# Two groups of work trade places in the software pipeline of the RWKV-7 scan, on TensorE, ScalarE and VectorE

## The chip, the core and the metric

The kernel runs on one core of a Trainium2 chip. The metric is the device time of one execution in microseconds. Lower is better.

## The reference

The program is a two-layer decoder trunk for 512 positions of width 1024: an RWKV-7 time mix, a mixture of experts, a block of sparse attention, a second mixture of experts, and a norm. The change touches only the recurrence inside the time mix, where each of 16 heads carries a 64 x 64 state along the sequence:

```python
def step(state, inp):
    r_t, w_t, k_t, v_t, a_t, b_t = inp
    sa = jnp.einsum('bhij,bhj->bhi', state, a_t)
    state = (state * w_t[:, :, None, :] + sa[..., None] * b_t[:, :, None, :]
             + v_t[..., None] * k_t[:, :, None, :])
    return state, jnp.einsum('bhij,bhj->bhi', state, r_t)
```

## The kernel before

The kernel has no scheduler: for each engine the order of its instructions is written out by hand, and semaphores tie the engines together. `X.wait_ge(sem, v)` stops engine X until the semaphore has reached v; `.then_inc(sem, 1)` raises it when the instruction has finished.

The recurrence is computed in chunks of C = 64 positions. Two heads share the 128 partitions, so 512 positions and 16 heads make 8 chunks times NP = 8 pairs of heads, PACKS = 64 packs. Pack n is pair n % 8 in chunk n // 8. Packs of one pair need each other's state, so pack n reads what pack n - 8 left.

A pack goes through six groups on TensorE (PE), and behind each stands an eviction out of its PSUM bank:

- **tr(n)**: three transposes of b, k and v into `p_tr` and two products into `p_late` (line 1518 and the two behind it). ScalarE copies `p_tr`, 384 columns, into `bkv_s` (line 678, semaphore `ev_tr`); VectorE multiplies `p_late` with masks into `ak_t` and `rbk` (lines 1006 and 1008, semaphore `ev_late`).
- **rh(n)**: two products into `p_rh`, one with the state, one with `ak_t` and `bkv_s` (lines 1571 and 1572). ScalarE copies it (line 709, `ev_rh`).
- **u(n)**: one product with `x_e` and the copy of rh (line 1528). VectorE copies it (line 1016, `ev_u`).
- **w(n)** and **u2(n)**: small 32 x 32 products with the inverse (lines 1537 and 1545), evicted by ScalarE (lines 685 and 686) and VectorE (lines 1022 and 1023).
- **y(n) and s(n)**: three products for the output and two for the state's update (lines 1555 to 1559). ScalarE copies y (line 702) and scales the old state (line 697); VectorE writes the new state (line 1030, `ev_s`).

GpSimd goes ahead of all: it expands b, k, v and a for the pack after the next (line 473) into `bkv_e`, which has two slots, and prepares `x_e` (line 510).

The loop runs over `tick` from 0 to 69. In one turn each engine works on several packs: tr on pack tick, rh on tick - 1, u on tick - 2, w on tick - 3, u2 on tick - 4, y and s on tick - 5. Before the change PE's turn is tr, u, w, u2, y and s, rh. ScalarE's is tr, w, scaled state, y, rh. VectorE's is tr, u, u2, s. The instructions of an engine stand in its program in that order.

All matmuls pass through the helper at line 1372, so most of PE's work carries this line; the transposes of the loop alone have line 1518, which makes them the mark of a turn in the trace.

Of the kernel before, what the change touches and what calls it, by code (L numbers as in the profile page):

```python
# [6 lines left out]
ALU = mybir.AluOpType  # L7
ACT = mybir.ActivationFunctionType
AX = mybir.AxisListType

P = 128
# [6 lines left out]
C = 64  # L18
NC = T // C
NP = 8  # L20
PACKS = NC * NP
# [59 lines left out]
def spread(ap, axis, n):  # L81

    ap = ap.unsqueeze(axis)
    return ap.broadcast_to([*ap.shape[:axis], n, *ap.shape[axis + 1:]])


def decoder_program(nc, d, out):
    stack = ExitStack()
    with stack:
# [36 lines left out]
        ident = cst("ident")  # L126
# [8 lines left out]
        r_T, a_T, b_T, k_T, v_T, g_T, l_T = (region(i).rearrange("p (m t) -> p m t", m=NP) for i in range(5, 12))  # L135
        ra_T = arena[:, 5 * U:7 * U].rearrange("p (w m t) -> p w m t", w=2, m=NP)
# [33 lines left out]
        bkv_e = stage(2, 384)  # L170
        a_e = stage(4, 128)
        x_e = stage(4, 128)
        ak_t = stage(4, 128)
        rbk = stage(8, 128)
        bkv_s = stage(8, 384)
        rhs_s = stage(2, 128)
# [4 lines left out]
        p_rh, p_u, p_w, p_u2 = bank[0][:, 0:128], bank[1][:, 0:128], bank[2][:, 0:64], bank[3][:, 0:64]  # L181
# [367 lines left out]
        def _(act):  # L549
# [119 lines left out]
                    r_out(m + 5)  # L669

            for tick in range(PACKS + 6):
                n = tick
                if n < PACKS:
                    act.wait_ge(sem("pe_tr"), n + 1)
                    if n >= 8:
                        act.wait_ge(sem("pe_s"), n - 7)
                        act.wait_ge(sem("ev_tr"), n - 7)
                    nc.scalar.activation(bkv_s[:, n % 8, :], p_tr, ACT.Copy).then_inc(sem("ev_tr"), 1)  # L678
                n = tick - 3
                if 0 <= n < PACKS:  # L680
                    act.wait_ge(sem("pe_w"), n + 1)
                    if n >= 2:
                        act.wait_ge(sem("pe_u2"), n - 1)
                        act.wait_ge(sem("ev_w"), n - 1)
                    nc.scalar.activation(w_s[32:64, n % 2, :], p_w[32:64, :], ACT.Copy)
                    nc.scalar.activation(w_s[96:128, n % 2, :], p_w[96:128, :], ACT.Copy).then_inc(sem("ev_w"), 1)
                n = tick - 4
                if 0 <= n < PACKS:
                    m, c = n % NP, n // NP
                    if c == 0:  # L690
                        act.wait_ge(sem("state_zero"), 1)
                    else:
                        act.wait_ge(sem("ev_s"), n - NP + 1)
                    if n >= 2:
                        act.wait_ge(sem("ev_s"), n - 1)
                        act.wait_ge(sem("s_decayed"), n - 1)
                    nc.scalar.activation(s_dec[:, n % 2, :], state[:, m, :], ACT.Copy,
                                         scale=chunk_decay[:, m, c:c + 1]).then_inc(sem("s_decayed"), 1)
                n = tick - 5
                if 0 <= n < PACKS:  # L700
                    act.wait_ge(sem("pe_y"), n + 1)
                    nc.scalar.activation(y_T[:, n % NP, (n // NP) * C:(n // NP) * C + C], p_y, ACT.Copy).then_inc(sem("ev_y"), 1)
                n = tick - 1
                if 0 <= n < PACKS:
                    act.wait_ge(sem("pe_rh"), n + 1)
                    if n >= 2:
                        act.wait_ge(sem("pe_u"), n - 1)
                        act.wait_ge(sem("ev_rh"), n - 1)
                    nc.scalar.activation(rhs_s[:, n % 2, :], p_rh, ACT.Copy).then_inc(sem("ev_rh"), 1)

            for m in range(NP):
                act.wait_ge(sem("y_centered"), m + 1)
# [110 lines left out]
            for tick in range(len(UNITS) + 4):  # L823
                n = tick - 2
# [7 lines left out]
                n = tick  # L832
# [22 lines left out]
        def _(dve):  # L855
# [139 lines left out]

            up64 = cst("upper64").rearrange("p (a t) -> p a t", a=2)
            for tick in range(PACKS + 6):
                n = tick
                if n < PACKS:
                    dve.wait_ge(sem("pe_tr"), n + 1)  # L1000
                    if n >= 4:
                        dve.wait_ge(sem("pe_rh"), n - 3)
                        dve.wait_ge(sem("ev_late"), n - 3)
                    if n >= 8:
                        dve.wait_ge(sem("pe_y"), n - 7)
                    nc.vector.tensor_tensor(ak_t[:, n % 4, :].rearrange("p (a t) -> p a t", a=2),
                                            spread(p_late[:, 128:192], 1, 2), up64, ALU.mult)
                    nc.vector.tensor_tensor(rbk[:, n % 8, :], p_late[:, 0:128], cst("upper_incl"),
                                            ALU.mult).then_inc(sem("ev_late"), 1)
                n = tick - 2  # L1010
                if 0 <= n < PACKS:
                    dve.wait_ge(sem("pe_u"), n + 1)
                    if n >= 4:
                        dve.wait_ge(sem("pe_s"), n - 3)
                        dve.wait_ge(sem("ev_u2"), n - 3)
                    nc.vector.tensor_copy(u_s[:, n % 4, :], p_u).then_inc(sem("ev_u"), 1)
                n = tick - 4
                if 0 <= n < PACKS:
                    dve.wait_ge(sem("pe_u2"), n + 1)
                    dve.wait_ge(sem("ev_u"), n + 1)  # L1020
                    u = u_s[:, n % 4, :]
                    nc.vector.tensor_tensor(u[32:64, 0:64], p_u2[32:64, :], u[32:64, 0:64], ALU.add)
                    nc.vector.tensor_tensor(u[96:128, 64:128], p_u2[96:128, :], u[96:128, 64:128],
                                            ALU.add).then_inc(sem("ev_u2"), 1)
                n = tick - 5
                if 0 <= n < PACKS:
                    m, c = n % NP, n // NP
                    dve.wait_ge(sem("pe_s"), n + 1)
                    dve.wait_ge(sem("s_decayed"), n + 1)
                    nc.vector.scalar_tensor_tensor(state[:, m, :], p_s, chunk_decay[:, m, c:c + 1],  # L1030
                                                   s_dec[:, n % 2, :], ALU.mult, ALU.add).then_inc(sem("ev_s"), 1)

            dve.wait_ge(sem("ev_s"), PACKS)
            dve.wait_ge(sem("ev_y"), PACKS)
# [335 lines left out]
        def _(pe):  # L1370
            def mm(dst, lhsT, rhs, start=True, stop=True):
                return nc.tensor.matmul(dst, lhsT, rhs, start=start, stop=stop)  # L1372
# [132 lines left out]
            pe.wait_ge(sem("bonus_ev"), NP)  # L1505
            pe.wait_ge(sem("operands_pool"), NP)
            for tick in range(PACKS + 6):
                n = tick
                if n < PACKS:
                    m, c = n % NP, n // NP  # L1510
                    pe.wait_ge(sem("ex_late"), n + 1)
                    if n:
                        pe.wait_ge(sem("ev_tr"), n)
                        pe.wait_ge(sem("ev_late"), n)
                    e = bkv_e[:, n % 2, :]
                    cs = slice(c * C, c * C + C)
                    for i in range(3):
                        nc.tensor.transpose(p_tr[:, P * i:P * i + P], e[:, P * i:P * i + P], ident)  # L1518
                    mm(p_late[:, 0:64], e[:, 0:128], r_T[:, m, cs])
                    mm(p_late[:, 64:192].rearrange("p (w t) -> p w t", w=2), e[:, 128:256],  # L1520
                       ra_T[:, :, m, cs]).then_inc(sem("pe_tr"), 1)
                n = tick - 2
                if 0 <= n < PACKS:
                    pe.wait_ge(sem("ev_rh"), n + 1)
# [23 lines left out]
                if 0 <= n < PACKS:  # L1548
# [8 lines left out]
                    mm(p_y, s8[:, 256:384], rbk[:, n % 8, 64:128], False, True).then_inc(sem("pe_y"), 1)  # L1557
                    mm(p_s, s8[:, 0:128], u_s[:, n % 4, :], True, False)
                    mm(p_s, s8[:, 128:256], s8[:, 256:384], False, True).then_inc(sem("pe_s"), 1)
                n = tick - 1  # L1560
                if 0 <= n < PACKS:
                    m, c = n % NP, n // NP
                    pe.wait_ge(sem("ev_tr"), n + 1)
                    pe.wait_ge(sem("ev_late"), n + 1)
                    if c:
                        pe.wait_ge(sem("ev_s"), n - NP + 1)
                    else:
                        pe.wait_ge(sem("state_zero"), 1)
                    if n:
                        pe.wait_ge(sem("ev_rh"), n)  # L1570
                    mm(p_rh, a_e[:, n % 4, :], state[:, m, :], True, False)
                    mm(p_rh, ak_t[:, n % 4, :], bkv_s[:, n % 8, 256:384], False, True).then_inc(sem("pe_rh"), 1)

            pe.wait_ge(sem("ev_y"), PACKS)
            pe.wait_ge(sem("ev_s"), PACKS)
# [390 lines left out]
```

## Time and profile before

| | before |
|---|---|
| median of 3 runs | 2144.1 us (2143.94 to 2144.53) |
| profiled execution, its own time | 2144.1 us |
| span of the profiled execution | 2142.1 us |
| mean granted TensorE clock | 0.957 |
| PE busy | 1938.5 us, 90% |
| the loop (first to last start of line 1518) | 329.8 to 515.2 us |

PE's busy time is that of its matmuls; PEld are the weight loads, which overlap them. A clock of 1.00 is the full granted clock of 2.4 GHz, 0.50 is 1.2 GHz. In a row, the entry in brackets is the idle time of the engine ahead of the work, and who ended it.

### The profile page before, as it was taken

What the parts mean: (1) busy time and instruction counts of PE and PEld (TensorE: products, weight loads), DVE (VectorE), ACT (ScalarE), POOL (GpSimd) and SP (SyncE); (2) the same over time, 40 slices, a digit from 0 to 9 for tenths busy, and PEclk for the clock granted to TensorE, in tenths of its full rate; (3) what the DMA queues carried; (4) which work ended last, traced back from release to release, by engine and by line L of the source; (5) the groups of instructions that cost most, each with busy time, mean ns of one, the idle gap of its engine ahead of it and who ended that gap; (6) DMA issues with size and microseconds to landing.
All of it is one profiled execution on the core that took longest, in us unless ns stands there. A gap on an engine that the chain in (4) does not pass through costs nothing.

```text
span 2142.1 us, 27449 instructions
## 1 busy us (share of the span) xinstructions
PE 1938.5 (90%) x10860; PEld 1075.7 (50%) x10860; DVE 700.1 (33%) x1545; ACT 433.7 (20%) x1094; POOL 191.5 (9%) x377
## 2 busy tenths in 40 slices
PE   6999969999879999999994999999989999999993
PEld 2344427998355444444442476666455444444441
DVE  5306784444843111111113304466223111111113
ACT  2314014665110000000002001466210000000001
POOL 0002017663000000000001000011000000000001
PEclk9999978999989999999996999999989999999996
DMA  9281320000174999999995612000254999999994
GB/s 274 41 165 52 98 79 1 2 2 2 57 341 202 418 431 427 426 424 431 427 375 194 186 40 79 11 31 21 118 220 176 416 423 428 428 430 428 426 415 143
DMA packets 71750, 497.47 MB, mean 232 GB/s; under 512 B 25796, under 2 KB 30404, under 8 KB 54470
## 3 DMA queue, kind: packets, MB, share of 16 engines
q1 hardware_dynamic: 56982, 465.20, 53.4%
q10 hardware_dynamic: 12336, 22.09, 4.2%
q0 software_dynamic: 2304, 8.39, 1.1%
q8 instruction: 90, 1.47, 0.3%
q14 instruction: 38, 0.31, 0.0%
HBM read 460.46 MB, written 34.14 MB: 231 GB/s over the span
## 4 chain that ended last, share of the span: by engine, by line
PE 82%; DVE 11%; issue 3%; DMA 2%; ACT 2%; POOL 1%; ACTq 0%; SPq 0%; DVEq 0%; POOLq 0%
PE bank L1372 77%; DVE arena L976 2%; PE bank L1838 2%; DVE arena L1175 1%; DVE arena L979 1%; PE bank L1518 1%; PE bank L1638 1%; DVE arena L1332 1%; PE bank L1380 1%; DMA arena<-y_rows,ints 1%; POOL arena L527 0%; DVE arena L964 0%; DVE arena L987 0%; DMA arena<-gram 0%; DVE arena L864 0%
## 5 line engine op out<-in xcount | busy, mean ns | idle before, releaser
L1372 PE MATMUL bank<-arena 128*64 128x512 f32 (+11 forms) x9336 | 1740.5, 424 | 67.9 <-DVE arena L1175 44.4
L1372 PEld LDWEIGHTS bank<-arena 128*128 128x128 f32 (+5 forms) x9336 | 911.1, 164 | 833.2 <-issue 723.5
L736 ACT ACTIVATE arena<-bank 128x512 f32<-128x512 f32 x64 | 38.2, 597 | 824.4 <-PE bank L1372 824.4
L1113 DVE TENSOR_TENSOR arena<-bank,vec 128x512 f32<-128x512 f32 x64 | 44.3, 692 | 346.3 <-PE bank L1372 346.3
L1167 DVE TENSOR_TENSOR arena<-arena,bank 128x256 f32<-128x256 f32 x64 | 27.0, 421 | 338.0 <-ACT arena L732 338.0
L527 POOL DMA_INDIRECT arena<-y_rows,ints x16 | 18.1, 1133 | 1234.1 <-DMA y_rows<-arena 1229.8
L473 POOL TENSOR_TENSOR arena<-arena,const 128x128 f32<-128x128 f32 x256 | 97.6, 414 | 63.9 <-PE bank L1372 62.7
L1372 PE MATMUL bank<-arena,const 128*128 128x512 f32 (+5 forms) x96 | 44.9, 616 | 36.8 <-DVE arena L987 21.1
L839 ACT ACTIVATE arena<-arena,small 128x128 f32<-128x128 f32 (+3 forms) x128 | 70.4, 552 | 25.1 <-DVE small L1332 25.1
L1175 DVE COPY arena<-bank 128x256 f32<-128x256 f32 x64 | 26.9, 420 | 145.7 <-PE bank L1638 145.7
L1332 DVE CUSTOM_DVE_ANT_0 arena<-bank,arena 128x128 f32<-128x128 f32 (+3 forms) x128 | 57.4, 486 | 30.9 <-PE bank L1372 30.9
L1838 PE MATMUL bank<-const,arena 128*128 128x128 f32 x320 | 48.5, 282 | 10.4 <-DVE arena L1343 10.4
L1838 PEld LDWEIGHTS bank<-const,arena 128*128 128x128 f32 x320 | 33.8, 141 | 39.1 <-issue 26.3
L551 ACT ACTIVATE arena<-arena 128x1024 f32<-128x1024 f32 x20 | 21.1, 1054 | 154.1 <-DVE arena L1061 59.4
L1372 PE MATMUL bank<-state,arena 128*128 128x128 f32 (+1 forms) x256 | 47.5, 316 | 1.9 <-DVE arena L887 1.9
L1372 PEld LDWEIGHTS bank<-arena,const 128*128 128x128 f32 (+1 forms) x96 | 17.6, 236 | 62.5 <-issue 28.1
L732 ACT ACTIVATE arena<-bank 128x256 f32<-128x256 f32 x64 | 24.6, 384 | 119.0 <-issue 79.4
L1380 PE MATMUL bank<-const,arena 128*128 128x128 f32 x96 | 20.3, 381 | 25.6 <-DVE arena L864 25.5
L1372 PEld LDWEIGHTS bank<-state,arena 128*128 128x128 f32 x256 | 41.7, 234 | 2.5 <-issue 2.3
L976 DVE TENSOR_TENSOR arena<-arena 128x8 f32<-128x8 f32 (+29 forms) x30 | 41.0, 1366 | 1.0
L543 POOL TENSOR_TENSOR arena<-arena 128x512 f32<-128x512 f32 x16 | 20.3, 1272 | 233.4 <-DVE arena L1359 233.4
L678 ACT ACTIVATE arena<-bank 128x384 f32<-128x384 f32 x64 | 31.4, 491 | 41.5 <-PE bank L1372 41.5
(206 smaller groups left out, 1092.6 us busy)
## 6 DMA issues: line engine op xcount, KB each, us to landing
arena<-m_w SPq DMA_DIRECT2D x64, 4096.0 KB, 21.2
arena<-m_w SPq DMA_DIRECT2D x64, 2048.0 KB, 13.7
y_rows<-arena ACTq DMA_DIRECT2D x128, 128.0 KB, 9.6
y_rows<-arena SPq DMA_DIRECT2D x2, 3840.0 KB, 41.4
arena<-kv_w SPq DMA_DIRECT2D x3, 2048.0 KB, 12.9
rev_bias<-arena ACTq DMA_DIRECT2D x1, 5120.0 KB, 55.7
arena<-a_wk SPq DMA_DIRECT2D x8, 512.0 KB, 15.8
arena<-a_wv SPq DMA_DIRECT2D x8, 512.0 KB, 3.8
```

Of the source, the lines that this page charges most:

```text
L473: nc_op = nc.gpsimd.tensor_tensor(dst.rearrange("p (a t) -> p a t", a=2), spread(src[:, m, c * C:c * C + C], 1, 2), mask, ALU.mult)
L678: nc.scalar.activation(bkv_s[:, n % 8, :], p_tr, ACT.Copy).then_inc(sem("ev_tr"), 1)
L736: nc.scalar.activation(yb[:, n % 2, :], bank[6 + n % 2][:, :], ACT.Copy).then_inc(sem("yb_ready"), 1)
L839: last = nc.scalar.activation(probs[:, n % 3, a, 0:P * (j + 1)], probs[:, n % 3, a, 0:P * (j + 1)], ACT.Exp, scale=-1.0, bias=low[:, n % 3 ...
L976: nc.vector.tensor_tensor(terms, solve[:, :, 0:i, 0:i], spread(solve[:, :, 0:i, i], 2, i), ALU.mult).then_inc(sem("solved"), 1)
L1113: nc.vector.tensor_tensor(xgT[:, p % 2, 4 * q:4 * q + 4, :], bank[2 + q][:, :].rearrange("p (k t) -> p k t", k=4), spread(v8(f"m_ln{l}")[: ...
L1167: nc.vector.tensor_tensor(gated[:, n % 2, :], silu_h[:, n % 2, :], bank[4 + n % 2][:, 256:512], ALU.mult).then_inc(sem("gated_ready"), 1)
L1175: nc.vector.tensor_copy(hT[:, n % 2, :, :, :], bank[n % 2][:, 0:256].rearrange("p (i q t) -> p i q t", i=2, q=2)).then_inc(sem("h_ready"), 1)
L1332: last = nc.vector.tensor_tensor_reduce(out=probs[:, n % 3, a, 0:P * (j + 1)], in0=bank[2 * (n % 2) + a][:, 0:P * (j + 1)], in1=bias_h[:, ...
L1372: return nc.tensor.matmul(dst, lhsT, rhs, start=start, stop=stop)
L1380: last = nc.tensor.transpose(bank[k][:, P * j:P * j + P], xn[:, j, P * k:P * k + P], ident)
L1838: last = nc.tensor.transpose(bank[4 + a][:, P * s:P * s + P], probs[:, n % 3, a, P * s:P * s + P], ident)
```

## The change

On three engines two groups trade places in the turn. On PE, tr(tick) moves from the start of the turn to its end and rh(tick - 1) from the end to the start. On ScalarE the two evictions of these groups do the same. On VectorE the eviction of tr moves from the start to the end. Every instruction and every wait keeps its form, its tile and its count; the packs that each group works on in a turn stay as they were. GpSimd and the DMA queues are not touched.

```diff
 @block.tensor
             for tick in range(PACKS + 6):
-                n = tick
-                if n < PACKS:
+                n = tick - 1
+                if 0 <= n < PACKS:
                     m, c = n % NP, n // NP
-                    pe.wait_ge(sem("ex_late"), n + 1)
+                    pe.wait_ge(sem("ev_tr"), n + 1)
+                    pe.wait_ge(sem("ev_late"), n + 1)
+                    if c:
+                        pe.wait_ge(sem("ev_s"), n - NP + 1)
+                    else:
+                        pe.wait_ge(sem("state_zero"), 1)
                     if n:
-                        pe.wait_ge(sem("ev_tr"), n)
-                        pe.wait_ge(sem("ev_late"), n)
-                    e = bkv_e[:, n % 2, :]
-                    cs = slice(c * C, c * C + C)
-                    for i in range(3):
-                        nc.tensor.transpose(p_tr[:, P * i:P * i + P], e[:, P * i:P * i + P], ident)
-                    mm(p_late[:, 0:64], e[:, 0:128], r_T[:, m, cs])
-                    mm(p_late[:, 64:192].rearrange("p (w t) -> p w t", w=2), e[:, 128:256],
-                       ra_T[:, :, m, cs]).then_inc(sem("pe_tr"), 1)
+                        pe.wait_ge(sem("ev_rh"), n)
+                    mm(p_rh, a_e[:, n % 4, :], state[:, m, :], True, False)
+                    mm(p_rh, ak_t[:, n % 4, :], bkv_s[:, n % 8, 256:384], False, True).then_inc(sem("pe_rh"), 1)
                 n = tick - 2
...
                     mm(p_s, s8[:, 128:256], s8[:, 256:384], False, True).then_inc(sem("pe_s"), 1)
-                n = tick - 1
-                if 0 <= n < PACKS:
...
+                n = tick
+                if n < PACKS:
...
 @block.scalar
             for tick in range(PACKS + 6):
-                n = tick
-                if n < PACKS:
-                    act.wait_ge(sem("pe_tr"), n + 1)
-                    if n >= 8:
-                        act.wait_ge(sem("pe_s"), n - 7)
-                        act.wait_ge(sem("ev_tr"), n - 7)
-                    nc.scalar.activation(bkv_s[:, n % 8, :], p_tr, ACT.Copy).then_inc(sem("ev_tr"), 1)
+                n = tick - 1
+                if 0 <= n < PACKS:
+                    act.wait_ge(sem("pe_rh"), n + 1)
+                    if n >= 2:
+                        act.wait_ge(sem("pe_u"), n - 1)
+                        act.wait_ge(sem("ev_rh"), n - 1)
+                    nc.scalar.activation(rhs_s[:, n % 2, :], p_rh, ACT.Copy).then_inc(sem("ev_rh"), 1)
...
```

Where "..." stands, the group is the same text as the one shown in its other place. VectorE's eviction of tr (seven lines from `dve.wait_ge(sem("pe_tr"), n + 1)` to the multiplication into `rbk`) moves from the first to the last group of its turn in the same way.

The order on PE in the steady loop, before. The row with `state,arena` 128x128 opens rh, line 1518 opens tr, the next 128x128 that waits for `ev_rh` is u, the four 32x64 rows are w and u2, the rest is y and s:

```order
L1372 MATMUL bank<-state,arena 128x128 [waits ev_s,ev_rh,ev_late,ev_tr]
L1372 MATMUL bank<-arena 128x128
L1518 MATMUL bank<-const,arena 128x128 [waits ev_late,ev_tr,ex_late]
L1518 MATMUL bank<-const,arena 128x128 x2
L1372 MATMUL bank<-arena 128x64
L1372 MATMUL bank<-arena 128x128
L1372 MATMUL bank<-arena 128x128 [waits ev_u,ex_x,ev_rh]
L1372 MATMUL bank<-arena 32x64 [waits ev_w,ev_u]
```

And now (the transposes have line 1569 in the changed kernel):

```order
L1569 MATMUL bank<-const,arena 128x128 [waits ev_late,ev_tr,ex_late]
L1569 MATMUL bank<-const,arena 128x128 x2
L1372 MATMUL bank<-arena 128x64
L1372 MATMUL bank<-arena 128x128
L1372 MATMUL bank<-state,arena 128x128 [waits ev_s,ev_rh,ev_late,ev_tr]
L1372 MATMUL bank<-arena 128x128
L1372 MATMUL bank<-arena 128x128 [waits ev_u,ex_x,ev_rh]
L1372 MATMUL bank<-arena 32x64 [waits ev_w,ev_u]
```

Before, rh(n - 1) stands ahead of tr(n + 1), and u(n - 1) behind both; now tr(n) is directly ahead of rh(n), with u(n - 1) behind.

The first turns of the loop on PE, before, with tr(0), tr(1), rh(0) and the start of tr(2):

```order
L1518 MATMUL bank<-const,arena 128x128 [waits ex_late,operands_pool,bonus_ev]
L1518 MATMUL bank<-const,arena 128x128 x2
L1372 MATMUL bank<-arena 128x64
L1372 MATMUL bank<-arena 128x128
L1518 MATMUL bank<-const,arena 128x128 [waits ev_late,ev_tr,ex_late]
L1518 MATMUL bank<-const,arena 128x128 x2
L1372 MATMUL bank<-arena 128x64
L1372 MATMUL bank<-arena 128x128
L1372 MATMUL bank<-state,arena 128x128 [waits state_zero,ev_late,ev_tr]
L1372 MATMUL bank<-arena 128x128
L1518 MATMUL bank<-const,arena 128x128 [waits ev_late,ev_tr,ex_late]
```

And now, with tr(0), rh(0) and tr(1), rh(1):

```order
L1569 MATMUL bank<-const,arena 128x128 [waits ex_late,operands_pool,bonus_ev]
L1569 MATMUL bank<-const,arena 128x128 x2
L1372 MATMUL bank<-arena 128x64
L1372 MATMUL bank<-arena 128x128
L1372 MATMUL bank<-state,arena 128x128 [waits state_zero,ev_late,ev_tr]
L1372 MATMUL bank<-arena 128x128
L1569 MATMUL bank<-const,arena 128x128 [waits ev_late,ev_tr,ex_late]
L1569 MATMUL bank<-const,arena 128x128 x2
L1372 MATMUL bank<-arena 128x64
L1372 MATMUL bank<-arena 128x128
L1372 MATMUL bank<-state,arena 128x128 [waits state_zero,ev_rh,ev_late,ev_tr]
L1372 MATMUL bank<-arena 128x128
```

The second group of the program was tr(1), which waits for the evictions of tr(0); now it is rh(0), which waits for the same.

On VectorE, a turn of the steady loop before (tr's masks, u, u2, state):

```order
L1006 TENSOR_TENSOR arena<-bank,const 128x128 [waits ev_late,pe_y,pe_rh,pe_tr]
L1008 TENSOR_TENSOR arena<-bank,const 128x128
L1016 COPY arena<-bank 128x128 [waits ev_u2,pe_s,pe_u]
L1022 TENSOR_TENSOR arena<-bank,arena 32x64 [waits ev_u,pe_u2]
L1023 TENSOR_TENSOR arena<-bank,arena 32x64
L1030 SCALAR_TENSOR_TENSOR state<-bank,small,arena 128x128 [waits s_decayed,pe_s]
```

And now, under the changed kernel's line numbers:

```order
L1004 COPY arena<-bank 128x128 [waits ev_u2,pe_s,pe_u]
L1010 TENSOR_TENSOR arena<-bank,arena 32x64 [waits ev_u,pe_u2]
L1011 TENSOR_TENSOR arena<-bank,arena 32x64
L1018 SCALAR_TENSOR_TENSOR state<-bank,small,arena 128x128 [waits s_decayed,pe_s]
L1028 TENSOR_TENSOR arena<-bank,const 128x128 [waits ev_late,pe_y,pe_rh,pe_tr]
L1030 TENSOR_TENSOR arena<-bank,const 128x128
```

The masks of tr stand behind the state update of the same turn.

## Rows read from the trace of the kernel before

**Rows 1.** The page: busy time of PE; the chain's shares by engine.
```profile
PE 1938.5 (90%) x10860; PEld 1075.7 (50%) x10860; DVE 700.1 (33%) x1545; ACT 433.7 (20%) x1094; POOL 191.5 (9%) x377
...
PE 82%; DVE 11%; issue 3%; DMA 2%; ACT 2%; POOL 1%; ACTq 0%; SPq 0%; DVEq 0%; POOLq 0%
```

**Rows 2.** Stretches: from:to, length, busy us (instructions), clock, DMA share, GB/s.
```profile
316.00:326.00 10.00, 8.50 (x9) 2.00 (x8) 9.86 (x14) 3.69 (x7) 7.23 (x5) 0.50 0.36 147
329.80:336.30 6.50, 5.78 (x26) 5.46 (x27) 0.98 (x4) 1.26 (x3) 5.54 (x15) 0.50 0.00 1
336.40:345.00 8.60, 8.60 (x84) 7.70 (x83) 4.03 (x18) 5.44 (x18) 7.46 (x20) 1.00 0.00 0
345.00:515.00 170.00, 170.00 (x1761) 157.98 (x1760) 84.53 (x342) 103.83 (x341) 106.72 (x281) 1.00 0.01 2
517.00:529.00 12.00, 10.13 (x96) 8.55 (x95) 4.26 (x16) 5.15 (x19) 0.00 (x0) 1.00 0.01 1
623.50:629.50 6.00, 6.00 (x43) 6.00 (x42) 0.00 (x0) 0.00 (x0) 0.00 (x0) 0.75 0.97 412
```

**Rows 3.** Single lines: count, duration ns min/median/max, first and last start.
```profile
L1518 PE MATMUL bank<-const,arena x192: 272/273/447, 329.8 to 515.2; 128*128 128x128 f32 x192
L678 ACT ACTIVATE arena<-bank x64: 491/491/492, 331.6 to 516.0; 128x384 f32<-128x384 f32 x64
L1008 DVE TENSOR_TENSOR arena<-bank,const x64: 280/281/281, 331.8 to 516.2; 128x128 f32<-128x128 f32 x64
```

**Rows 4.** Timeline of one turn: start, duration, engine, line, [idle before <- who].
```profile
400.54 0.39 PE L1372 MATMUL bank<-state,arena 128*128 128x128 f32 x2
...
400.99 0.49 PE L1518 MATMUL bank<-const,arena 128*128 128x128 f32 x3
...
401.31 1.08 PE L1372 MATMUL bank<-arena 128*128 128x64 f32 x14
401.96 0.49 ACT L678 ACTIVATE arena<-bank 128x384 f32<-128x384 f32 x1 [0.50 <-PE bank L1372]
401.96 0.29 DVE L1006 TENSOR_TENSOR arena<-bank,const 128x128 f32<-128x128 f32 x1 [0.87 <-PE bank L1372]
402.01 1.53 POOL L473 TENSOR_TENSOR arena<-arena,const 128x128 f32<-128x128 f32 x4 [1.10 <-PE bank L1372]
402.17 0.28 DVE L1008 TENSOR_TENSOR arena<-bank,const 128x128 f32<-128x128 f32 x1
...
403.37 0.22 ACT L702 ACTIVATE arena<-bank 128x64 f32<-128x64 f32 x1
...
403.74 0.35 DVE L1030 SCALAR_TENSOR_TENSOR state<-bank,small,arena 128x128 f32<-128x128 f32 x1 [0.60 <-PE bank L1372]
...
403.99 0.49 PE L1518 MATMUL bank<-const,arena 128*128 128x128 f32 x3
```

**Rows 5.** Timeline of the first turns, PE, then VectorE.
```profile
329.84 0.87 PE L1518 MATMUL bank<-const,arena 128*128 128x128 f32 x3 [2.57 <-POOL arena L473]
...
332.24 0.87 PE L1518 MATMUL bank<-const,arena 128*128 128x128 f32 x3 [0.67 <-DVE arena L1008]
...
334.64 0.45 PE L1518 MATMUL bank<-const,arena 128*128 128x128 f32 x1
...
331.82 0.28 DVE L1008 TENSOR_TENSOR arena<-bank,const 128x128 f32<-128x128 f32 x1
```

**Rows 6.** Timeline of the loop's end: PE, ScalarE, then PE's second wait.
```profile
517.54 0.39 PE L1372 MATMUL bank<-state,arena 128*128 128x128 f32 x2
517.76 0.39 PE L1372 MATMUL bank<-arena 128*128 128x128 f32 x2
518.52 0.68 PE L1372 MATMUL bank<-arena 128*128 128x128 f32 x6 [0.37 <-ACT arena L709]
...
518.19 0.28 ACT L709 ACTIVATE arena<-bank 128x128 f32<-128x128 f32 x1 [0.59 <-PE bank L1372]
...
521.37 0.49 PE L1372 MATMUL bank<-arena 128*128 128x128 f32 x2 [0.37 <-ACT arena L709]
```

More of the change, by code:

```diff
@@ L702, in _ @@
                     nc.scalar.activation(y_T[:, n % NP, (n // NP) * C:(n // NP) * C + C], p_y, ACT.Copy).then_inc(sem("ev_y"), 1)
-                n = tick - 1
-                if 0 <= n < PACKS:
[L705 to L709, printed above, removed]
+                n = tick
+                if n < PACKS:
+                    act.wait_ge(sem("pe_tr"), n + 1)
+                    if n >= 8:
+                        act.wait_ge(sem("pe_s"), n - 7)
+                        act.wait_ge(sem("ev_tr"), n - 7)
+                    nc.scalar.activation(bkv_s[:, n % 8, :], p_tr, ACT.Copy).then_inc(sem("ev_tr"), 1)
             for m in range(NP):
@@ L997, in _ @@
             for tick in range(PACKS + 6):
-                n = tick
-                if n < PACKS:
[L1000 to L1009, printed above, removed]
                 n = tick - 2
@@ L1031, in _ @@
                                                    s_dec[:, n % 2, :], ALU.mult, ALU.add).then_inc(sem("ev_s"), 1)
+                n = tick
+                if n < PACKS:
+                    dve.wait_ge(sem("pe_tr"), n + 1)
+                    if n >= 4:
+                        dve.wait_ge(sem("pe_rh"), n - 3)
+                        dve.wait_ge(sem("ev_late"), n - 3)
+                    if n >= 8:
+                        dve.wait_ge(sem("pe_y"), n - 7)
+                    nc.vector.tensor_tensor(ak_t[:, n % 4, :].rearrange("p (a t) -> p a t", a=2),
+                                            spread(p_late[:, 128:192], 1, 2), up64, ALU.mult)
+                    nc.vector.tensor_tensor(rbk[:, n % 8, :], p_late[:, 0:128], cst("upper_incl"),
+                                            ALU.mult).then_inc(sem("ev_late"), 1)
             dve.wait_ge(sem("ev_s"), PACKS)
@@ L1559, in _ @@
                     mm(p_s, s8[:, 128:256], s8[:, 256:384], False, True).then_inc(sem("pe_s"), 1)
-                n = tick - 1
-                if 0 <= n < PACKS:
+                n = tick
+                if n < PACKS:
                     m, c = n % NP, n // NP
[L1563 to L1568, printed above, removed]
-                    if n:
-                        pe.wait_ge(sem("ev_rh"), n)
-                    mm(p_rh, a_e[:, n % 4, :], state[:, m, :], True, False)
-                    mm(p_rh, ak_t[:, n % 4, :], bkv_s[:, n % 8, 256:384], False, True).then_inc(sem("pe_rh"), 1)
+                    pe.wait_ge(sem("ex_late"), n + 1)
+                    if n:
+                        pe.wait_ge(sem("ev_tr"), n)
+                        pe.wait_ge(sem("ev_late"), n)
+                    e = bkv_e[:, n % 2, :]
+                    cs = slice(c * C, c * C + C)
+                    for i in range(3):
+                        nc.tensor.transpose(p_tr[:, P * i:P * i + P], e[:, P * i:P * i + P], ident)
+                    mm(p_late[:, 0:64], e[:, 0:128], r_T[:, m, cs])
+                    mm(p_late[:, 64:192].rearrange("p (w t) -> p w t", w=2), e[:, 128:256],
+                       ra_T[:, :, m, cs]).then_inc(sem("pe_tr"), 1)
             pe.wait_ge(sem("ev_y"), PACKS)
```

2 lines of the change are left out of this document (removed).

## The prediction, as it stood before the result

> **What bounds the kernel now.** I read the page first, then the stretches, then one turn of the loop, then its first and its last turns. On the page PE is busy for 90% of the span and makes 82% of the chain that ended last [rows 1], so the question is what PE does while the edited loop runs. The stretches answer it: between 345 and 515 us PE is busy for 170.00 of 170.00 us at clock 1.00, while VectorE is busy for half of that, ScalarE for 61%, GpSimd for 63% and the DMA engines for 1% [rows 2]. So the loop is bound by PE alone, with not one gap, and no transfer runs beside it behind which a longer loop could hide. The transposes' line runs 64 times (192 instructions in threes) from 329.8 to 515.2 us [rows 3], and in the steady part it starts at 400.99 and again at 403.99 [rows 4]: a turn takes 3.00 us.
>
> In that turn the reader should see who waits for whom. The groups that read the results of the transposes and of the "late" products (ScalarE's copy of 384 columns, VectorE's two masks) start at 401.96, after idle times of 0.50 and 0.87 us that PE ends [rows 4]. PE never waits for them, because the rh product that needs them is issued a whole group of matmuls later. Their time costs nothing today.
>
> **The change, part by part.** No instruction is added, removed or made longer. PE's order in a turn was tr(n), u(n-2), w(n-3), u2(n-4), y and s(n-5), rh(n-1); now rh(n-1) opens the turn and tr(n) closes it. Seen around the loop, tr(n) is now directly followed by rh(n), which waits for ev_tr(n) and ev_late(n), the evictions of just what tr(n) wrote. Before, u, w, u2, y, s and rh(n-1) and also tr(n+1) stood between them. ScalarE and VectorE are turned in the same way, so each evicts tr(n) last in its turn.
>
> *The wait on PE.* One such wait, at clock 1.00, is worked out from the trace. The evictions of tr start at 401.96; ScalarE needs 0.49, VectorE's second mask ends at 402.17 + 0.28 = 402.45 [rows 4], and both durations are the same in all 64 turns [rows 3], so both end at 402.45. The matmuls before a release end 0.04 before the eviction starts (517.76 + 0.39 = 518.15, eviction 518.19 [rows 6]), so tr ends at 401.92. In an unbroken stream the next matmul starts 0.17 before the end of the one before it (517.54 + 0.39 against 517.76 [rows 6]), so without a wait PE would have gone on at 401.75. With the wait it goes on when the release arrives. Two rows give the way back to PE. In the first turn PE waits for the very same line of VectorE: it ends at 331.82 + 0.28 = 332.10 and PE starts at 332.24, 0.14 later [rows 5]. At the end of the loop PE waits for one eviction of ScalarE: 518.19 + 0.28 = 518.47, start 518.52, 0.05 later [rows 6]. After a wait the first pair of matmuls takes 0.49 where it takes 0.39 in the stream [rows 6], 0.10 more. So a wait costs 402.45 + 0.14 + 0.10 - 401.75 = 0.94 us by the first and 0.85 by the second. I take 0.92, near the first, since it is the same pair of releasers; the ends are 0.85 and 0.94.
>
> *How often.* 64 values of n have a tr followed by its rh. Before, one turn already had this wait: tr(1) behind tr(0), where PE idles 0.67 us [rows 5]; in the new order that place is rh(0) behind tr(0). So 63 waits are new: 63 x 0.92 = +58.0 us (53.6 to 59.2).
>
> The Trainium skill, in "TensorE: Matmul & The Clock Gate", section "Step-by-step: what each phase is for", says that PE's queue may pull a weight load ahead of matmuls in flight. If it also pulled rh's weights past the wait, the 0.10 of the first pair would be hidden and the term would be 63 x 0.82 = 51.7 and the time 2198 us, a relative of rival 2. The pair of 0.49 at 521.37 [rows 6] does not bear it out, since its weights had long been there to be loaded.
>
> *What goes away.* At the end of the loop no tr stands between rh and u any more, and PE waits for rh's eviction in two turns, 0.37 us idle at 518.52 and at 521.37 [rows 6]. In the new order w, u2, y and s stand between rh(62) or rh(63) and its u, so both go. Each costs 518.52 - (518.15 - 0.17) + 0.10 = 0.64, so -1.3 us. Inside the loop the eviction of rh had tr as its cover and now has the rest of the turn: no gap there before, none after.
>
> *What could be late next.* On ScalarE the tr eviction now queues behind the y copy, which in this turn ran from 403.37 to 403.59; on VectorE behind the state update, 403.74 to 404.09 [rows 4]. The s matmuls end 0.04 before that update starts, at 403.70, and tr takes from 400.99 to 401.92, 0.93 us, of which its first instruction overlaps by 0.17; so tr ends 0.76 after s, at 404.46 in these numbers, 0.37 after VectorE is free. Neither engine makes it later. GpSimd's expansions for two turns ahead start at 402.01, just behind tr, and take 1.53 [rows 4]; with a longer turn they have more room. The state product reads the update of eight packs back, made at least two turns earlier. Cost of all these: nothing.
>
> *The clock.* Before, the loop starts at clock 0.50 and has it until 336.3; from 336.4 on it has 1.00 [rows 2]. The level matters: two turns at the beginning take 2.40 us each (329.84, 332.24, 334.64 [rows 5]), and tr and rh together take 2.40 at 0.50 against about 1.2 at 1.00 (400.54 to 401.75 [rows 4]). PE had run without a gap from 332.24 when the clock rose (of its 0.72 us of idle time in 329.8 to 336.3 [rows 2] 0.67 stand at 332.24 [rows 5]), whereas from 316 to 326 it was busy 8.50 of 10.00 us, with gaps, and stayed at 0.50 [rows 2]. The new first turns have a gap of about 0.7 us each, with 2.4 us of work between in the first two, more as u and w join; they last 3.1 to 4.1 us at clock 0.50. So the fifth begins near 345; there u2, and in the sixth y and s, have joined, and the stretches without a gap are 3.3 and then over 5 us long. So I expect the rise some 7 to 14 us later than before. About three quarters of that time is PE work at half speed, whose half is lost: 10 x 0.75 / 2 = +3.8 us, with 0 and 6 as ends; I take 3.5. Once at 1.00 I expect it to stay: from 517 to 529 PE was busy for 10.13 of 12.00 us, and the clock stayed 1.00 [rows 2]. In the new turn PE idles about 0.7 of 3.92 us, the same share.
>
> **Sum.** 58.0 - 1.3 + 3.5 = +60.2 us. The profiled execution took 2144.1 us around a span of 2142.1, which is also the median of the three runs, so the forecast is 2144.1 + 60.2 = 2204 us, 2.8% slower. The steady turn should take 3.92 us. The ends of the terms give 2144.1 + 53.6 - 1.3 + 0 = 2196 and 2144.1 + 59.2 - 1.3 + 6 = 2208; the phases behind the loop begin at other moments of the clock's changes, which I allow 3 us on either side.
>
> **Rivals.**
> 1. *The clock does not settle.* The turn keeps a gap in each, and the clock stays or falls to 0.50. For it: the stretch 316 to 326, and 623.5 to 629.5, where PE was busy the whole 6.00 us and yet had only 0.75 on the mean [rows 2], so that a busy PE is no promise. Against it: 517 to 529. Price: each turn has 3.00 us of PE work more, so 58 turns at 0.50 are +174, 2378 us; half of them 2291; a late rise of 20 us more is +8, 2212. The same page of the Trainium skill, section "A second HAM failure mode: psum-queue depth-cycling", warns that a PE with many micro-idles between groups of matmuls can swing between the two levels. By that rule the time would be near the 2291; the 12 us at 517 do not follow it.
> 2. *Shorter waits.* The release reaches PE as fast as in rows 6 and the first pair is covered: 0.75 a turn, 63 x 0.75 = 47.3, so 2144.1 + 47.3 - 1.3 + 3.5 = 2194 us (the 0.85 of the lower end, less the 0.10). For it the 0.05 at 518.52, against it the 0.14 at 332.24 and the 0.49 at 521.37.
> 3. *Not slower.* The one mechanism is that PE's wait is filled: a matmul whose inputs are ready is run in the gap. It decides at the point where 0.84 us of wait is covered; the matmuls behind rh(n), u(n-1) and the rest, have all their inputs and make 3.00 - 1.21 = 1.8 us, more than enough. Then only the two waits at the end go: 2142.8 us. Against it: in the rows at 332.24 and 518.52 PE stands idle until the release, with ready work behind the waiting one, so it takes its matmuls in their order.
> 4. *The change does not do what it says.* The order listed for PE shows rh behind its own tr, so this is left without a chance.
>
> **How the numbers follow.** Forecast as summed 0.82; rival 1 0.10, most of it a late rise or a partial loss; rival 2 0.05; rival 3 0.03. The range reaches from rival 2's number to rival 1's late rise with the 3 us for the phases behind and a little more: 2194 to 2217. About 0.2% (4.3 us) is what a measurement of this kernel can tell from no change. Slower by more: everything but rival 3, 0.97. Rival 3's 1.3 us is within 0.2%, 0.02; with the 3 us of the phases behind on the good side it would be faster, 0.01.
>
> **What would show it.** Right: the distance of the transposes' starts 3.90 to 3.94 us; on PE an idle time of 0.6 to 0.7 us before the product that reads the state, ended by VectorE's second mask or ScalarE's copy, 64 times; busy share of PE in the loop about 83%; the two waits for the copy of rh at the end gone; clock 1.00 reached between 343 and 350 us. Wrong: a turn of 3.0 us, a wait ended by GpSimd or by the state update, stretches at clock 0.50 inside the steady loop, or an end of the loop that moves by 60 us while the program's end does not.

## The result, and the profile after

The changed kernel takes 2200.1 us (median of 4 runs, 2197.18 to 2215.65) against 2144.0 us (2141.41 to 2144.53): the ratio over all the runs is 1.0279, with a 95% interval of 1.023 to 1.0327 (the two medians alone give 1.026). It is slower, by 56.1 us. The forecast was 2204 us, 2.8% slower.

| | before | after |
|---|---|---|
| profiled execution, its own time | 2144.1 us | 2202.1 us |
| span | 2142.1 us | 2200.1 us |
| mean granted TensorE clock | 0.957 | 0.954 |
| PE busy | 1938.5 us, 90% | 1958.9 us, 89% |
| first transpose of the loop to first product behind the loop | 329.84 to 529.62, 199.8 us | 330.34 to 589.48, 259.1 us |

The page of after, in the two lines that answer to [rows 1]:

```profile
PE 1958.9 (89%) x10860; PEld 1085.4 (49%) x10860; DVE 705.7 (32%) x1545; ACT 433.7 (20%) x1094; POOL 190.6 (9%) x377
...
PE 81%; DVE 11%; ACT 3%; issue 3%; DMA 2%; POOL 1%; ACTq 0%; SPq 0%; DVEq 0%; POOLq 0%
```

The page alone would nearly hide the change: the same counts of instructions, one point less of PE's share, and ScalarE's part of the chain up from 2% to 3%. The stretches and one turn show it. Three stretches of after's loop, with the columns of [rows 2]:

```profile
330.00:354.00 24.00, 20.52 (x100) 17.99 (x100) 4.86 (x19) 6.17 (x19) 11.53 (x31) 0.50 0.00 0
354.00:365.00 11.00, 9.12 (x90) 7.99 (x89) 4.39 (x17) 5.49 (x18) 5.68 (x15) 1.00 0.01 2
365.00:570.00 205.00, 171.72 (x1648) 151.91 (x1646) 83.82 (x319) 96.85 (x318) 100.37 (x265) 1.00 0.01 2
```

Where PE was busy for 170.00 of 170.00 us [rows 2], it is now busy for 171.72 of 205.00, 84%. No other engine has become the bound: each of them is busy for a smaller share than before. One turn of after, the timeline of all engines, with the columns of [rows 4] (line 709 is now the copy of tr with 384 columns, lines 1028 and 1030 are VectorE's masks, line 1569 the transposes):

```profile
449.86 0.49 PE L1569 MATMUL bank<-const,arena 128*128 128x128 f32 x3
...
450.18 0.61 PE L1372 MATMUL bank<-arena 128*128 128x64 f32 x4
450.83 0.49 ACT L709 ACTIVATE arena<-bank 128x384 f32<-128x384 f32 x1 [0.97 <-PE bank L1372]
...
451.04 0.28 DVE L1030 TENSOR_TENSOR arena<-bank,const 128x128 f32<-128x128 f32 x1
451.39 0.30 PEld L1372 LDWEIGHTS bank<-state,arena 128*128 128x128 f32 x2 [0.79 <-ACT arena L709]
451.42 0.46 PE L1372 MATMUL bank<-state,arena 128*128 128x128 f32 x2 [0.63 <-ACT arena L709]
...
453.72 0.49 PE L1569 MATMUL bank<-const,arena 128*128 128x128 f32 x3
```

The turn takes 453.72 - 449.86 = 3.86 us where it took 3.00 [rows 4]. The reader should see the same evictions as before, with the same durations, but now PE's next group comes behind them: tr ends at 450.79, both engines end at 451.32 (450.83 + 0.49, and 451.04 + 0.28), and only then rh begins, with 0.63 us of idle time that was not there before. The waits of PE over the whole of after's loop count it (us in total, times, longest):

```profile
PE bank L1372 <- ACT arena L709: 40.2, 64, 0.6
```

### The profile page after: what moved, and what is told of

Read it like the earlier page. It is cut to its first block, busy times and chain, and to the rows that moved or that the text cites. A ratio compares the mean times of both kernels' runs of the same rounds, so it can differ in the third digit from the quotient of the medians.

```text
span 2200.1 us, 27449 instructions
## 1 busy us (share of the span) xinstructions
PE 1958.9 (89%) x10860; PEld 1085.4 (49%) x10860; DVE 705.7 (32%) x1545; ACT 433.7 (20%) x1094; POOL 190.6 (9%) x377
## 4 chain that ended last, share of the span: by engine, by line
PE 81%; DVE 11%; ACT 3%; issue 3%; DMA 2%; POOL 1%; ACTq 0%; SPq 0%; DVEq 0%; POOLq 0%
PE bank L1372 76%; DVE arena L976 2%; PE bank L1838 2%; ACT arena L709 1%; DVE arena L1175 1%; DVE arena L979 1%; PE bank L1569 1%; PE bank L1638 1%; DVE arena L1332 1%; PE bank L1380 1%; DMA arena<-y_rows,ints 1%; DVE arena L964 0%; DVE arena L1211 0%; DVE arena L987 0%; DMA arena<-gram 0%
## 5 line engine op out<-in xcount | busy, mean ns | idle before, releaser
L1372 PE MATMUL bank<-state,arena 128*128 128x128 f32 (+1 forms) x256 | 52.8, 337 | 42.1 <-ACT arena L709 40.2
L1004 DVE COPY arena<-bank 128x128 f32<-128x128 f32 x64 | 18.7, 292 | 68.7 <-PE bank L1372 68.7
```

## Experiments

The theory at this point: PE runs its groups in their order, so what a turn costs is decided by how much PE work stands between tr(n) and rh(n), against the time of tr's evictions. Rivals: that the evictions' new place on ScalarE and VectorE (last in the turn, behind the y copy and the state update) is what costs; and that a good part of the loss is the clock, which [rows 2] showed at 0.50 for the first 6.5 us only.

### More work between tr and rh

Two kernels with tr last on all engines, as in the change, but with rh moved back. In the first rh stands behind u, w and u2 (on ScalarE its copy stands behind w):

```diff
 @block.tensor, the order of the groups in a turn
-    tr(tick), u, w, u2, y and s, rh(tick - 1)
+    u, w, u2, rh(tick - 1), y and s, tr(tick)
```

> The changed kernel with rh moved behind u, w and u2, so that these three stand between tr(n) and rh(n) on PE (ScalarE's copy of rh goes behind its copies of w). Wait theory: from the last matmul of tr to the first behind u, w and u2 there are 0.67 us in a stream, the release needs 0.90, so 0.2 to 0.25 us of wait is left: turn 3.20 to 3.25 us, program about 2160 us. Rival (any gap in the turn and the place of the evictions at its end cost, not the distance): the turn stays at 3.8 us or more, 2195 to 2200 us.

Measured: 2154.1 us (2150.52 to 2157.07), ratio 1.0057 (1.0041 to 1.0074), with 3.20 us from one rh to the next. The turn is the expected one; the time is 6 us below the expected 2160. From one rh to the next, the timeline of PE:

```profile
448.12 0.46 PE L1372 MATMUL bank<-state,arena 128*128 128x128 f32 x2 [0.16 <-ACT arena L709]
449.76 0.49 PE L1569 MATMUL bank<-const,arena 128*128 128x128 f32 x3
...
451.32 0.46 PE L1372 MATMUL bank<-state,arena 128*128 128x128 f32 x2 [0.16 <-ACT arena L709]
```

The same wait, ended by the same line, with 0.16 us of it left over: u, w and u2 cover the rest. In the second kernel rh stands behind y and s too:

```diff
 @block.tensor, the order of the groups in a turn
-    tr(tick), u, w, u2, y and s, rh(tick - 1)
+    u, w, u2, y and s, rh(tick - 1), tr(tick)
 @block.scalar, @block.vector
-    tr(tick) first
+    tr(tick) last
```

> The changed kernel with rh moved behind y and s, directly ahead of the transposes of the next pack; tr and its evictions stay last in the turn on all three engines. All other groups stand between tr(n) and rh(n) again. Wait theory: no wait in the steady turn, 3.00 us; a few waits of 0.2 to 0.9 us in the first five turns and the two at the end as in the kernel before, clock 1.00 a little later; program 2145 to 2149 us. Rival (the evictions of tr at the end of the turn are what costs): turn near 3.86 us and 2195 us or more.

Measured: 2141.56 us (10 runs) against 2143.16 (15 runs), ratio 0.9998 (0.9988 to 1.0008). A stretch of its loop, columns as in [rows 2], and the turn:

```profile
345.00:515.00 170.00, 170.00 (x1756) 158.15 (x1756) 83.78 (x339) 103.08 (x340) 107.53 (x285) 1.00 0.01 2
...
448.20 0.49 PE L1569 MATMUL bank<-const,arena 128*128 128x128 f32 x3
...
451.20 0.49 PE L1569 MATMUL bank<-const,arena 128*128 128x128 f32 x3
```

With the evictions of tr in the very place that the change gives them, PE is again busy for all of 170 us and the turn is 3.00. The first rival falls: what costs is that rh stands directly behind tr, not the place of the evictions. The time came out 3 us below the lower end of the expected 2145 to 2149, and no different from before.

### The other half: PE's new order with the old evictions

```diff
 @block.tensor only
-    tr(tick), u, w, u2, y and s, rh(tick - 1)
+    rh(tick - 1), u, w, u2, y and s, tr(tick)
```

> The new order on PE alone; ScalarE and VectorE keep the order of the kernel before. Wait theory (PE waits because rh(n) stands directly behind tr(n), and the wait is as long as the evictions between them take): ScalarE now has the copy of tr(n), then w, the scaled state and y, and only then rh(n-1), for whose copy rh(n) on PE waits too. That is 0.49 + 0.43 + 0.40 + 0.22 + 0.28 = 1.82 us of copies and their gaps in place of 0.49, so the turn is 5.1 to 5.3 us in place of 3.86, and the program 2280 to 2295 us. Rival (the loss comes from ScalarE and VectorE, which now evict tr last in their turn): undoing their half gives the turn back to between 3.00 and 3.86 us, 2144 to 2200 us.

Measured: 2414.3 us (2413.03 and 2415.5), ratio 1.1267. The expected size was missed by 119 to 134 us. The timeline of PE, then ScalarE, in two turns (here line 678 is the copy of tr, line 709 that of rh), and the loop with three short stretches of it:

```profile
421.93 0.85 PE L1569 MATMUL bank<-const,arena 128*128 128x128 f32 x3
...
425.62 0.77 PE L1372 MATMUL bank<-state,arena 128*128 128x128 f32 x2 [1.98 <-ACT arena L709]
...
429.83 0.85 PE L1569 MATMUL bank<-const,arena 128*128 128x128 f32 x3
...
433.51 0.77 PE L1372 MATMUL bank<-state,arena 128*128 128x128 f32 x2 [1.98 <-ACT arena L709]
...
431.56 0.49 ACT L678 ACTIVATE arena<-bank 128x384 f32<-128x384 f32 x1 [6.09 <-PE bank L1372]
...
433.09 0.27 ACT L709 ACTIVATE arena<-bank 128x128 f32<-128x128 f32 x1
...
330.00:780.00 450.00, 329.15 (x1890) 295.45 (x1891) 89.57 (x363) 103.96 (x362) 119.57 (x317) 0.62 0.00 1
416.50:419.50 3.00, 1.02 (x9) 0.75 (x7) 1.49 (x6) 1.71 (x6) 1.89 (x5) 1.00 0.00 0
420.00:446.00 26.00, 20.06 (x105) 18.07 (x105) 4.45 (x18) 5.14 (x18) 5.67 (x15) 0.50 0.00 1
447.20:450.20 3.00, 1.02 (x11) 0.82 (x14) 1.49 (x6) 1.71 (x6) 1.89 (x5) 1.00 0.00 0
```

The wait itself is the one expected: ScalarE does everything of its turn in one piece, from 431.56 to 433.36, and PE, idle for 1.98 us, goes on behind the last copy. What was not expected is the clock: these two turns take 7.90 us each, with the matmuls at half speed, and the mean over 450 us of loop is 0.62. That is 2 x (1 - 0.62) x 450 = 342 us at 0.50. The other 108 us do little good, as the stretches at 1.00 above lie where PE waits: it is busy for 1.02 of 3.00 us there. So an estimate from these rows leaves 329.15 - 108 x 0.34 = 292 us of PE's work in the 342 us. In the split kernel below, PE's part of a turn is 5.92 us at 0.50 (6.35 - 0.43) and 3.23 us at 1.00 (3.66 - 0.43), so that 45% of it is lost: about 130 us, the amount by which the expectation was short. So the new order of the evictions, which costs nothing in the kernel above, is needed once PE has its new order; and rival 1 of the prediction is a real danger of this loop.

### Shorter evictions in front of rh

rh reads only 128 of tr's 384 copied columns, and only the first mask. In this kernel ScalarE copies those columns first and VectorE signals behind the first mask; everything else is the changed kernel:

```diff
-nc.scalar.activation(bkv_s[:, n % 8, :], p_tr, ACT.Copy).then_inc(sem("ev_tr"), 1)
+nc.scalar.activation(bkv_s[:, n % 8, 256:384], p_tr[:, 256:384], ACT.Copy).then_inc(sem("ev_tr_v"), 1)
+nc.scalar.activation(bkv_s[:, n % 8, 0:256], p_tr[:, 0:256], ACT.Copy).then_inc(sem("ev_tr"), 1)
...
-                                            spread(p_late[:, 128:192], 1, 2), up64, ALU.mult)
+                                            spread(p_late[:, 128:192], 1, 2), up64, ALU.mult).then_inc(sem("ev_ak"), 1)
...
-                    pe.wait_ge(sem("ev_tr"), n + 1)
-                    pe.wait_ge(sem("ev_late"), n + 1)
+                    pe.wait_ge(sem("ev_tr_v"), n + 1)
+                    pe.wait_ge(sem("ev_ak"), n + 1)
```

> The changed kernel with the evictions of tr split: ScalarE first copies the 128 columns that rh reads (0.28 us) and signals, then the other 256; VectorE signals behind its first mask (0.29 us), and rh waits for these two signals alone. Wait theory: the release comes 0.2 us earlier, so the wait is 0.66 in place of 0.865 us, turn 3.66 us, program 13 us less than the changed kernel, near 2187 us. Rival (the length of the wait is set by something else, the way of a signal or the restart of PE): the turn stays at 3.86 us.

Measured: 2194.0 us (2182.41 to 2207.25), ratio 1.0221 (1.0175 to 1.0268), where 2187 was expected. Two stretches of its loop, with two state products in each:

```profile
328.00:396.00 68.00, 62.02 (x317) 54.77 (x317) 15.89 (x61) 19.69 (x73) 25.21 (x67) 0.50 0.00 1
396.50:580.00 183.50, 161.88 (x1551) 143.22 (x1552) 79.09 (x301) 94.57 (x351) 95.02 (x251) 1.00 0.01 2
...
352.17 0.77 PE L1373 MATMUL bank<-state,arena 128*128 128x128 f32 x2 [0.43 <-ACT arena L709]
...
358.52 0.76 PE L1373 MATMUL bank<-state,arena 128*128 128x128 f32 x2 [0.43 <-ACT arena L709]
...
447.92 0.46 PE L1373 MATMUL bank<-state,arena 128*128 128x128 f32 x2 [0.43 <-ACT arena L709]
...
451.58 0.46 PE L1373 MATMUL bank<-state,arena 128*128 128x128 f32 x2 [0.43 <-ACT arena L709]
```

At clock 1.00 the turn is 3.66 us (447.92 to 451.58) and the idle time 0.43 instead of 0.63, as expected: the evictions that rh waits for end 0.20 us earlier and the turn is 0.20 shorter. But this execution was the slowest of the four: for 68 us of the loop the clock stayed at 0.50, with turns of 6.35 us (352.17 to 358.52). The mean clocks of the four runs go with their times: 0.945 and 0.948 in those of 2207.25 and 2202.08 us, 0.958 and 0.956 in those of 2182.41 and 2185.98. The gain of the split and the loss to the clock can't be told apart in the times alone.

The same kernel, with PE waiting for VectorE's second mask again and only ScalarE split:

```diff
-                    pe.wait_ge(sem("ev_ak"), n + 1)
+                    pe.wait_ge(sem("ev_late"), n + 1)
```

> The split of e4 on ScalarE alone: rh waits for ScalarE's first 128 columns, but for both masks of VectorE. In the changed kernel the trace names ScalarE as the one that ends PE's wait, though VectorE's second mask ends in the same hundredth. Wait theory (the later of the two releases): VectorE alone still sets it, the turn stays at 3.86 us and the trace now names VectorE. Rival (ScalarE's copy is the wait, as the trace says): the turn falls to 3.66 us as in e4. Read by the turn at clock 1.00; the program's time hangs on when the clock rises, 2195 to 2225 us.

Measured: 2206.2 us (2194.91 and 2217.57), ratio 1.0293. The timeline of one turn, all engines:

```profile
449.85 0.28 ACT L709 ACTIVATE arena<-bank 128x128 f32<-128x128 f32 x1 [0.97 <-PE bank L1373]
...
450.06 0.28 DVE L1031 TENSOR_TENSOR arena<-bank,const 128x128 f32<-128x128 f32 x1
...
450.44 0.46 PE L1373 MATMUL bank<-state,arena 128*128 128x128 f32 x2 [0.63 <-ACT arena L709]
```

The turn stays at 3.86 us, with the idle time of 0.63: the second mask alone holds rh as long as the pair did. The bracket still names ScalarE's line 709, which I had expected to see replaced by VectorE's. But that copy ended at 450.13, and PE began at 450.44, 0.10 behind the mask's end at 450.34. The name in a bracket isn't always the engine that decides.

This trace shows one thing more. Its turn is that of the changed kernel, but its clock rose earlier:

```profile
327.48 0.87 PE L1570 MATMUL bank<-const,arena 128*128 128x128 f32 x3 [2.57 <-POOL arena L473]
...
580.74 4.53 PE L1373 MATMUL bank<-arena,const 128*128 128x512 f32 x10 [0.54 <-DVE state L1019]
...
333.00:336.30 3.30, 3.11 (x13) 2.85 (x13) 0.34 (x3) 0.39 (x3) 1.50 (x5) 0.50 0.01 2
336.80:345.00 8.20, 6.86 (x67) 5.93 (x67) 2.97 (x12) 4.31 (x17) 5.22 (x14) 1.00 0.00 0
```

Its loop was at 0.50 for about 9 us instead of 24 and took 580.74 - 327.48 = 253.3 us instead of 259.1: with the same wait in every turn, 15 us less at 0.50 gave 5.9 us.

### The clock taken out

The three kernels before, changed and split, each with matmuls that nothing reads put on PE ahead of the loop, so that it goes into the loop without gaps behind it:

```diff
+            def keep_busy(times):
+                for _ in range(times):
+                    mm(bank[5][:, :], head_ones, cst("scan_keep"))
+
+            keep_busy(19)
             for m in range(NP):
...
                 mm(bank[6 + m % 2][:, :], head_ones, tmp[:, 3, m % 2, :]).then_inc(sem("bonus_mm"), 1)
+                keep_busy(1)
+            keep_busy(2)
```

> The kernel before with matmuls that nothing reads put into TensorE's idle time ahead of the loop: 19 of 512 columns behind the projection of r, one behind each bonus product, two more ahead of the loop. Clock theory: TensorE keeps clock 1.00 into the loop, so the 6.5 us at 0.50 there become about 3.3 us; turn 3.00 us, program 3 us less than before, about 2140 us. Rival (the added matmuls get in the way of the bonus products): 2150 us or more.

> The changed kernel with the same added matmuls as in e6. Clock theory (what the changed kernel loses beyond its waits is the longer time at clock 0.50 in the first turns, and that is why its times spread over 18 us): clock 1.00 from the first turn on, turn 3.86 us throughout, program 6 to 9 us less than the changed kernel, 2191 to 2195 us, its excess over e6 63 x 0.865 - 1.3 = 53 us, and times within 6 us of each other. Rival (the gaps in the turns bring the clock down whatever it was at the start): stretches at 0.50 inside the loop, 2200 us or more.

> e4 (evictions of tr split, rh waits for the first parts) with the same added matmuls. In e4 the turn at clock 1.00 was 3.67 us as expected, but the profiled execution had 68 us of the loop at 0.50 with turns of 6.35 us. Clock theory: clock 1.00 throughout, 63 x 0.667 - 1.3 = 40.7 us over e6, near 2181 us, times close together. Rival (gaps bring the clock down): a stretch at 0.50 again and times spread over 20 us as in e4.

| with the added matmuls | time, us | ratio to before | turn, us | over the first line |
|---|---|---|---|---|
| kernel before | 2139.12 (10 runs, to 2142.86) | 0.9981 (0.9972 to 0.9991) | 3.00 | |
| changed kernel | 2192.44 (2187.66 to 2193.82) | 1.0223 (1.0205 to 1.0242) | 3.86 | +53.3 |
| split | 2179.71 (2176.71 to 2181.13) | 1.0169 (1.0152 to 1.0186) | 3.67 | +40.6 |

One stretch of the loop of the changed kernel so treated, columns as in [rows 2]:

```profile
330.00:560.00 230.00, 191.77 (x1829) 169.19 (x1829) 92.83 (x354) 108.28 (x355) 117.40 (x311) 1.00 0.01 2
```

The clock is 1.00 from the loop's first microsecond in all three. The excess over the first line is then the waits alone: 63 x 0.865 - 1.3 = 53.2 against 53.3 measured, and 63 x 0.667 - 1.3 = 40.7 against 40.6. That the medians agree to 0.1 us is luck: in the traces the loops, up to the first product behind them, take 197.7, 249.8 and 237.3 us, so the excesses are 52.1 and 39.6, both 1.1 us short of the sum. In the first turns of the kernel before at 1.00 PE now waits for GpSimd, 0.23 and 0.19 us, which is a part of it. The changed kernel's four runs lie within 6.2 us of each other instead of 18.5, and its median is 7.7 us lower (the median of the kernel before, which ran beside both, was itself 1.8 us lower this time). The kernel before with the added matmuls is 3 to 4 us faster than without them, the best of all that ran; 2.1 us of that lie in its loop (197.7 against 199.8).

## Why the prediction was right, point by point

**PE is the only bound: right.** The changed loop shows no wait of PE for GpSimd or for the state update, and with the transposes last but rh far behind them PE fills the turn again at 3.00 us.

**The wait: right in kind, too long by 0.055 us.** The prediction took 0.92 a turn, near the upper of two ends, for the reason that the pair of releasers was the same. Measured is 0.865 (63 turns; 0.80 and 0.07 in the rows of after), nearer the lower end of 0.85. In the rows of after tr ends at 450.79, so that PE would have gone on at 450.62; it goes on at 451.42, 0.80 later, and its first pair takes 0.46 instead of 0.39. The release took 0.10 us (taken 0.14, with 0.05 as the other end) and the first pair cost 0.07 (taken 0.10). Over 63 waits that is -3.5 us. The 0.14 was read where the transposes of tr(1) wait, and it stays 0.14 there at full clock: in the kernel before with the added matmuls the second mask ends at 329.77 and tr(1) starts at 329.91.

```profile
329.49 0.28 DVE L1008 TENSOR_TENSOR arena<-bank,const 128x128 f32<-128x128 f32 x1
...
329.91 0.52 PE L1526 MATMUL bank<-const,arena 128*128 128x128 f32 x3 [0.67 <-ACT arena L678]
```

rh behind the same pair of releasers waits 0.10 at either clock; at 0.50, in after's first turn, the mask ends at 332.31 + 0.28 = 332.59 and rh starts at 332.69. So the step that failed is the choice of row: the same pair of releasers, but another group that waits for them.

By the Trainium skill ("TensorE: Matmul & The Clock Gate", "Step-by-step: what each phase is for"), weight loads are pulled ahead of matmuls. In after's turn the load for rh starts at 451.39, 0.07 behind the release at 451.32, so here it isn't pulled past a wait, and the first pair keeps its 0.07. The variant of 2198 us, worked out for a load that passes the wait, lies within 2.1 us of the measured time, but not by that mechanism: its wait of 0.82 is 0.045 us too short, and what brought the measured time down to it is the release of 0.10 in place of 0.14.

**How often: right.** One wait in each of 64 turns, as PE's waits of after show (40.2 us in 64 waits), 63 of them new. With the added matmuls, at a clock that stays 1.00, the loop's excess of 52.1 us is within 1.1 us of count times price.

**The two waits at the end: gone, as said.** The end of after's loop on PE, with the columns of [rows 6]:

```profile
578.93 0.46 PE L1372 MATMUL bank<-state,arena 128*128 128x128 f32 x2 [0.63 <-ACT arena L709]
579.23 0.85 PE L1372 MATMUL bank<-arena 128*128 128x128 f32 x12
580.28 1.58 PE L1372 MATMUL bank<-arena 128*128 128x64 f32 x18
```

Behind rh(63) PE goes on with no idle time, where [rows 6] has 0.37 us twice.

**The clock: the term was mis-sized, 6.2 us instead of 3.5.** I had placed the rise between 343 and 350 us; it came at 354, after 23.7 us of loop at 0.50 instead of 6.5. The loop as a whole is 59.4 us longer, of which 54.5 - 1.3 are the waits, which leaves 6.2. The prediction's formula gives the same, 17.2 us more, three quarters of it PE work, half of that lost, 6.4, but by two errors that nearly cancel: PE was busy for 20.52 of 24.00 us, 86%, and 45% of its work at 0.50 is lost (5.92 us against 3.23 a turn in the split kernel), which gives 6.7. The 15 us less of the kernel with ScalarE alone split gave 5.9. What failed is the step that read a rise "some 7 to 14 us later" from the length of the stretches without a gap; its upper end, 6 us, was exceeded too. The first turns of after on PE, as [rows 5] has them of before, and the first rh at full clock:

```profile
330.34 0.87 PE L1569 MATMUL bank<-const,arena 128*128 128x128 f32 x3 [2.57 <-POOL arena L473]
...
332.69 0.77 PE L1372 MATMUL bank<-state,arena 128*128 128x128 f32 x2 [0.63 <-ACT arena L709]
...
354.82 0.46 PE L1372 MATMUL bank<-state,arena 128*128 128x128 f32 x2 [0.63 <-ACT arena L709]
```

"Once at 1.00 I expect it to stay" held for the steady turns in every trace of the changed kernel and its variants, except where PE alone had its new order.

**The phases behind the loop: within the 3 us allowed.** The span has 0.5 us more ahead of the loop and 1.9 less behind it: 59.4 + 0.5 - 1.9 = 58.0, the difference of the two spans. The medians differ by 56.1.

**The total** is nearer to the forecast than its largest terms, and that is luck: the waits were taken 3.5 us too high, the clock 2.7 too low, and the rest is -1.4 where nothing was taken.

**Rival 1 was nearer than its chance of 0.10.** One run of the changed kernel took 2215.65 us with a mean clock of 0.948 over its span; the fastest took 2197.18 with 0.956. Counted as 2 x (1 - clock) x time, that is 230 and 193 us at 0.50, 37 more, for 18.5 us of time. By the turns of the split kernel, 6.35 us at 0.50 and 3.66 at 1.00, 42% of the time at 0.50 is lost, 16 us of 37; that the rest of the spread is the clock's too is not shown, as there is no trace of that run. The rival's price was a little high: such a turn takes 2.69 us more, not 3.00. The two kernels in which the clock did worse, 342 and 68 us at 0.50, show the mechanism. The Trainium skill warns of it in "TensorE: Matmul & The Clock Gate", "A second HAM failure mode: psum-queue depth-cycling": gaps between groups of matmuls let the clock swing between its levels. The loop of PE's new order alone does what that section says, with a mean of 0.62 and 1.00, 0.50 and 1.00 in the three stretches shown; the steady loop of the changed kernel, at 84% busy and clock 1.00 for 235 us, does not.

**Open:** why a release took 0.05 us for u behind ScalarE's copy, 0.10 for rh and 0.14 for tr behind the same pair of evictions, and 0.15 for rh behind ScalarE's last copy where PE alone had its new order (433.36 to 433.51); the clock's level made no difference for rh and tr behind the pair; and what decides the microsecond at which the clock rises, which was 24, 9 and 68 us into three loops with a gap in each turn. Nothing here tells these.

## What to carry to other kernels

On an engine that takes its work in order, a producer and its consumer need other work between them that is as long as the eviction in the middle: here 0.87 us of cover were missing in each of 63 turns, and moving rh behind three small groups gave back all but 0.20. Work out the cover in microseconds from the timeline before moving a group, and move its evictions in step with it: PE's new order alone cost 271 us where the whole change cost 56. A loop with a gap in each turn is best entered with TensorE already at its full clock: here such loops that began at 0.50 stayed there for up to 68 us, and with the added matmuls they were at 1.00 throughout.

## What the hardware showed that was not expected

- A nearly busy PE was no promise of a rise. In the split kernel PE was busy for 62.02 of 68.00 us, 91%, in its slow stretch, and the clock stayed 0.50; the same loop at 1.00 is busy for only 88% (161.88 of 183.50 us) and stayed at 1.00. One and the same loop held either level for long, and PE's busy share did not tell which.
- 29 matmuls that nothing reads, put ahead of the loop, made the kernel before faster by 3 to 4 us and lowered the changed one's median by 7.7.
- A wait for two engines was put down to the one that had ended 0.31 us before PE went on (450.13 against 450.44), not to the one that had ended 0.10 before.
